# Constant products on the tensor engine around the sums of squares of a decoder step

**Profile.** One profiled execution on the slowest core, in us unless ns is written; L12 is line 12 of the kernel. 1 busy time (PEld: TensorE's weight loads), 2 busy tenths in 40 slices (PEclk: granted clock), 3 DMA queues, 4 the chain that ended last, 5 costly groups with the idle time before them and its releaser, 6 DMA issues.

```text
span 2472.8 us, 41417 instructions
## 1 busy us (share of the span) xinstructions
PE 2192.2 (89%) x16853; PEld 2085.5 (84%) x16853; DVE 1435.4 (58%) x3208; ACT 914.5 (37%) x1183; POOL 463.7 (19%) x412
## 2 busy tenths in 40 slices
PE   6899999999999969856454997978999999999996
PEld 6899999999999959846442445978999999999996
DVE  6655555555555674578886224556555555555556
ACT  3344344444344443211113143334444344344443
POOL 4510000000000160744442011134000000000004
PEclk9999999999999979977775998989999999999999
DMA  7355555555555527388688994433555555555551
GB/s 253 133 185 181 185 175 186 178 181 172 187 187 171 188 85 242 110 274 264 219 267 289 320 330 143 153 123 134 188 175 179 186 177 180 181 186 181 178 186 54
DMA packets 229120, 467.72 MB, mean 189 GB/s; under 512 B 11873, under 2 KB 12770, under 8 KB 228146
## 3 DMA queue, kind: packets, MB, share of 16 engines
q1 hardware_dynamic: 227426, 460.71, 55.4%
q0 software_dynamic: 1504, 4.36, 0.5%
HBM read 456.34 MB, written 8.68 MB: 188 GB/s over the span
## 4 chain that ended last, share of the span: by engine, by line
PE 74%; DVE 11%; DMA 6%; POOL 3%; issue 3%; SPq 2%; ACT 1%; POOLq 0%; DVEq 0%; ACTq 0%
PE ps L446 23%; PE ps L447 23%; PE ps L448 23%; DVE k_cache L1278 7%; DMA k_cache<-win_k 3%; PE ps L687 1%; DMA v_cache<-win_v 1%; POOL acc L1543 1%; SPq L358 1%; DVE y L1146 1%; DMA k_cache<-sb_k 1%; DVE wl L1084 1%; PE ps L699 1%; SPq L357 1%; DVE xl L1096 1%
## 5 line engine op out<-in xcount | busy, mean ns | idle before, releaser
L446 PE MATMUL ps<-xh,wh 128*128 128x264 f32 (+1 forms) x3840 | 1122.2, 292 | 170.3 <-POOL wl L1605 109.8
L1084 DVE TENSOR_TENSOR wl<-raw,wh 128x1024 fp32r<-128x1024 f32 x605 | 749.9, 1243 | 759.5 <-ACT wh L772 759.4
L772 ACT ACTIVATE wh<-raw 128x1024 fp32r<-128x1024 f32 x656 | 690.5, 1058 | 1221.4 <-PE ps L448 990.9
L447 PE MATMUL ps<-xl,wh 128*128 128x264 f32 (+1 forms) x3840 | 1115.0, 290 | 0.0
L448 PE MATMUL ps<-xh,wl 128*128 128x264 f32 (+1 forms) x3840 | 1113.6, 290 | 0.0
L446 PEld LDWEIGHTS ps<-xh,wh 128*128 128x128 f32 x3840 | 749.1, 195 | 184.1 <-POOL wl L1605 114.3
L447 PEld LDWEIGHTS ps<-xl,wh 128*128 128x128 f32 x3840 | 748.0, 195 | 0.0
L448 PEld LDWEIGHTS ps<-xh,wl 128*128 128x128 f32 x3840 | 745.9, 194 | 0.0
L446 PE MATMUL ps<-hh,wh 128*128 128x264 f32 x1408 | 400.0, 284 | 0.0
L448 PE MATMUL ps<-hh,wl 128*128 128x264 f32 x1408 | 399.9, 284 | 0.0
L447 PE MATMUL ps<-hl,wh 128*128 128x264 f32 x1408 | 399.8, 284 | 0.0
(11 more groups left out here) (207 smaller groups left out, 1045.0 us busy)
## 6 DMA issues: line engine op xcount, KB each, us to landing
raw<-w_gu SPq DMA_DIRECT2D x176, 1024.0 KB, 4.9
raw<-w_down SPq DMA_DIRECT2D x88, 1024.0 KB, 5.0
raw<-w_in SPq DMA_DIRECT2D x40, 1024.0 KB, 6.7
k_cache<-sb_k SPq DMA_DIRECT2D x128, 256.0 KB
v_cache<-sb_v SPq DMA_DIRECT2D x128, 256.0 KB
raw<-w_out SPq DMA_DIRECT2D x16, 1024.0 KB, 5.1
raw<-w_mem_kv SPq DMA_DIRECT2D x8, 1024.0 KB, 10.2
k_cache<-win_k SPq DMA_DIRECT2D x16, 384.0 KB
```

The source lines that it names most:

```text
L446: pe.matmul(out, w_hi, rh(k0 + kk), start=first and kk == 0, stop=False)
L447: pe.matmul(out, w_hi, rl(k0 + kk), start=False, stop=False)
L772: act.activation(wh[:, c % UNIT_SLOTS], raw[:, raw_slot, 2 * (c % 2):2 * (c % 2) + 2], ACT.Copy).then_inc(hi_made, 1)
L1084: dve.tensor_tensor(wl[:, c % UNIT_SLOTS], raw[:, (c // 2) % RAW_SLOTS, part], wh[:, c % UNIT_SLOTS].bitcast(F32), ALU.subtract).then_inc( ...
```

**Old kernel.**

| what | value |
|---|---|
| time, median of 3 | 2477.51 us |
| time of the profiled execution | 2474.81 us |
| its span | 2472.8 us |
| TensorE busy | 2192.2 us (89%) |
| VectorE / ScalarE / GpSimd busy | 58% / 37% / 19% |
| mean granted TensorE clock | 0.938 |
| granted clock, 870 to 875, 875 to 885, 885 to 890 us (around the sum of post1) | 0.62, 0.50, 0.67 |
| granted clock, 1640 to 1650, 1650 to 1660 us (around the sum of postm) | 0.80, 0.51 |
| granted clock, 2445 to 2450, 2450 to 2455 us (around the sum of post2) | 0.82, 0.50 |

**Task.**

```python
def rms_norm(x, g):
    xf = x.astype(jnp.float32)
    y = xf * lax.rsqrt(jnp.mean(xf * xf, axis=-1, keepdims=True) + RMS_EPS)
    return (y * g.astype(jnp.float32)).astype(x.dtype)

def ffn_sublayer(x, g_pre, w_gu, w_down, g_post):
    return x + HALF_STEP * rms_norm(swiglu(rms_norm(x, g_pre), w_gu, w_down), g_post)

def mixer_output(x, o_a, o_b, o_m, g_out_a, g_out_b, g_out_m, w_out, g_post):
    ...
    return x + rms_norm(h @ w_out, g_post)
```

**Modification.** Two lists of products of the identity with the cosine table (128x264, float32) are written to a PSUM bank whose content has already been read and is not read again before it is overwritten. 24 products stand ahead of the sum over partitions at post1, postm and post2, 32 behind it at post1 and postm. Ahead of them stands a wait for the earlier blocks of the bank to have been read. The results of these products are not used.

```diff
--- before.py
+++ after.py
@@ -35,6 +35,7 @@
 RAW_SLOTS = 4
 UNIT_SLOTS = 4
 AHEAD = 3
+FIRST_FILL, SECOND_FILL = 24, 32
 CH_MEM = 0
 CH_FFN1 = CH_MEM + 8
 CH_IN = CH_FFN1 + 12 * FF_STEPS
@@ -464,6 +465,11 @@
                           ).then_inc(summed, 1)
 
 
+            def stay_busy(n, bank):
+
+                for _ in range(n):
+                    pe.matmul(ps[bank][:, 0:TOK], ident[:], cosT[:], start=True, stop=True)
+
             pe.wait_ge(first_loaded, 16 * 3)
             pe.transpose(ps[7][:, 0:P], gain_rows[:], ident[:]).then_inc(gains_turned, 1)
             pe.wait_ge(mem_loaded, 32)
@@ -539,8 +545,12 @@
                         gate_up(i + a, v)
                         down(i + (a - 1), a % 2, v + 16)
                 down(FF_STEPS - 1, (FF_STEPS - 1) % 2, u0 - 8 + 24 * FF_STEPS, end=True)
+                pe.wait_ge(y_added[l], 16 + 16 * FF_STEPS - 4)
+                stay_busy(FIRST_FILL, 1)
                 pe.wait_ge(y_added[l], 16 + 16 * FF_STEPS)
                 sum_partitions(("post1", "post2")[l], 0)
+                if l == 0:
+                    stay_busy(SECOND_FILL, 1)
 
             def wait_one(j, s, n):
                 if j == 0:
@@ -734,8 +744,11 @@
                     else:
                         pe.wait_ge(out_read, 4 * (g - 2) + j + 1)
                 group(u_out + 8 * g, TOK, 4 * ((g + 1) % 2), out_done, guard, xl_ready["out"] if g == 0 else None)
+            pe.wait_ge(out_read, 12)
+            stay_busy(FIRST_FILL, 5)
             pe.wait_ge(out_read, 16)
             sum_partitions("postm", 0)
+            stay_busy(SECOND_FILL, 1)
 
             ffn(1, CH_FFN2, "ffn2", lambda j: wait_one(j, rooted, nth("postm")), lambda j: None, lambda: None)
```

**Effect.** The edit cost 0.96% of the run time.

The kernel with the products takes 2500.16 us (median of 6 runs, 2495.12 to 2501.68) against 2477.16 us before (6 runs, 2471.01 to 2481.85): a ratio of 1.0096, 95% interval 1.0076 to 1.0116. The span of its profiled execution is 2498.2 us against 2472.8, 25.4 us longer.

A forecast was written before the change was run, and what follows sets the result against it. At the three places a chain through the last block's squares, GpSimd's sum, root and reciprocal was taken to bound the kernel, not TensorE. 20.1 - 0.5 + 12.0 - 4.5 - 4 = 23 us more: 2500 us, range 2490 to 2507.

The forecast's parts named there:

- What one product costs: Each added full float32 product: two instructions holding the array 0.23 us each, 0.46 us the pair; 24 about 11.0, 32 about 14.7.
- Ahead of the sums: At post1, postm and post2, 24 products overrun TensorE's idle time by 4.5, 7.1 and 8.5 us, 20.1 together.
- Behind the sums: Behind the first two sums, 32 products take 14.7 us against 8.7 idle: 6.0 us each, 12.0 together.
- the shorter sums: The three sums themselves gain, above all the first, 1.22 us at half clock against 0.68: 0.5 us.
- What comes back: Time regained: 4.5 us from first units at full clock and 4 us from VectorE and GpSimd running on.
- VectorE and GpSimd run on meanwhile: These two engines go on working during the added products, which gives back say 4 us.
- The clock's part: First unit of 24 products at full clock: at most 2.9 us back at each of two places, say 4.5.
- The way in which it could have ended faster: At 0.24 us a float32 product nearly all fits the waits; near 2470 us; chance 0.05 for faster by over 0.2%.

The follow-up runs named there:

- the 32 alone: Against the kernel before, only the 32 products behind the sums of post1 and postm are added, none ahead of the sums: 2490.57 us, ratio 1.0048.

**Why the prediction was right.**

The main cause of the longer time: the lists of constant products are longer than the waits that they were put into, and TensorE works its queue in order, so what comes behind a list waits for it. 24 products take 10.68 us where TensorE had waited 6.46, 3.91 and 2.49 us for a sum; 32 take 14.24 us where it had waited 8.7. The kernel with the lists takes 2500.16 us against 2477.16, 1.0096 times as long, and in the profiled executions 24.93 us are lost at the three places. With 13, 8 and 5 products ahead of the sums and 18 behind two of them, so that every list ends inside its wait, it takes 2472.1 us against 2478.26 for the kernel before, timed with it, and the loss is gone.

**What one product costs.** The prediction put a constant product at 0.46 us, from the sum of the same form, each of whose two instructions lasts 0.12 us longer than a short-format (fp32r) product; measured is 0.445 us. The small excess comes from the row it was read from: its median of 0.404 us is over sums at both levels of the clock, while an instruction of the constant product, all at the upper one, lasts 0.386. This was the step that decided, between two prices a factor of two apart: at 0.24 us a product nearly everything would have fitted. That case was built by halving the columns: with products of 132 columns a list of 24 takes 5.40 us, one of 32 takes 7.20, and the kernel is faster than before, 2469.2 us. The Trainium skill, in "FP8 and Floating Point Precision", section "TensorE Precision Notes", says that true float32 takes four passes through the array; the traces agree as far as the ratio goes, 0.445 us for a float32 product against 0.12 us from one fp32r product of the same width to the next, 3.7 times.

**Ahead of the sums.** Forecast were 4.5, 7.1 and 8.5 us of delay for the lists of 24 behind the first feed-forward (post1), the output projection (postm) and the second feed-forward (post2), 20.1 together. The sums start 4.06, 6.61 and 8.03 us later after the last product, 18.7 together. With only the 24 products ahead of the sums the kernel takes 2497.4 us, 19.1 more than before. It could have been that the lists slow the work that the sums wait for. They do not: GpSimd's last addition ends 6.62, 4.07 and 2.64 us after the last product, against 6.60, 4.04 and 2.63 before. Its timeline ahead of the first sum, before and after (start us, duration us, instruction, [idle before]):

```profile
867.45 7.67 POOL L1543 TENSOR_TENSOR acc<-acc,sq 128x264 f32<-128x264 f32 x8 [1.64 <-ACT sq L799]
...
865.67 7.70 POOL L1556 TENSOR_TENSOR acc<-acc,sq 128x264 f32<-128x264 f32 x8 [1.64 <-ACT sq L812]
```

At the third place nothing that TensorE does behind the sum gives anything back: its transposes wait there, and VectorE's 16 scalings (13.37 us, as before) and the last copies pace the end. The chain of work there in the kernel with both lists (start us, duration us, what; L471 is the constant product, L464 the sum):

```profile
2462.82 10.68 PE ps L471 x48
2473.50 0.46 PE ps L464 x2
2473.98 0.49 ACT root L803
2474.49 1.81 DVE r_post L1115
2476.33 13.37 DVE y L1159 x16
```

**Behind the sums.** Forecast were 6.0 us at each of two places, less half a microsecond for the shorter sums. From the start of the sum to the first unit of 24 products of the next weights it was 14.49 us at both, against 9.96 and 9.36 before: 4.53 and 5.13 us, 9.7 together. The overrun is smaller than forecast for two reasons: the list took 14.05 us up to the first unit and not 14.7, and it starts 0.44 us after the start of the sum, while the wait that it fills was counted only from the end of the sum.

**What comes back.** This is the term that was mis-sized: 8.5 us were forecast beside the half microsecond of the sums, 4.5 from the clock and 4 from engines that run on; 0.39, 2.79 and 0.25 us came back, 3.4 together (8.59, 11.74 and 8.03 us of delay at the first unit or the last sum, of which 8.20, 8.95 and 7.78 were left). It went unnoticed in the total, since the overruns, 28.4 us, had been put 3.2 too high (20.1 - 0.5 + 12.0 = 31.6). So two errors nearly cancel: 31.6 - 8.5, or 23.1 us, was forecast, and 28.4 - 3.4, or 25.0 us, is what the profiled executions show, 23.0 the medians. The mechanism was right; that the time came out right to a microsecond is luck.

Of the two parts, "VectorE and GpSimd run on meanwhile" failed. The clock's part came nearly as forecast: from the first product to ScalarE's next weight split, which waits for that unit, it takes 3.37 us at both places in place of 4.64 and 5.75, so 1.27 and 2.38 us, 3.65 together against 4.5. That is already more than the 3.18 us that came back at these two places, so nothing is left for engines that run on. VectorE's timeline, one line before and two after (start us, duration us, instruction, [idle before]):

```profile
890.95 1.23 DVE L1084 TENSOR_TENSOR wl<-raw,wh 128x1024 fp32r<-128x1024 f32 x1 [3.08 <-ACT wh L772]
...
888.68 0.89 DVE L1109 SCALAR_TENSOR_TENSOR xl<-xT,G,xh 128x264 fp32r<-128x264 f32 x2
896.50 1.23 DVE L1097 TENSOR_TENSOR wl<-raw,wh 128x1024 fp32r<-128x1024 f32 x1 [6.94 <-ACT wh L785]
```

and ScalarE's, one line before and one after:

```profile
889.86 1.06 ACT L772 ACTIVATE wh<-raw 128x1024 fp32r<-128x1024 f32 x1 [6.26 <-PE ps L448]
...
895.41 1.06 ACT L785 ACTIVATE wh<-raw 128x1024 fp32r<-128x1024 f32 x1 [10.12 <-PE ps L449]
```

VectorE's next weight split waits for ScalarE's, and that for a unit which TensorE has used up; so VectorE stops at the same instruction as before and waits 6.94 us (3.08 before) until the first unit is through. The scalings behind that split wait with it, though the reciprocal they need had been ready since 880.5 us: VectorE's queue is in order too.

**What the clock gave.** Before, the granted clock was 0.50 from 875 to 885 us; with the lists it is 1.00 there, but the gain is short. Windows of the kernel after (from:to us, length, busy us and instructions of PE, PEld, DVE, ACT, POOL, granted clock, DMA share, GB/s):

```profile
880.00:885.00 5.00, 5.00 (x24) 4.29 (x23) 4.96 (x8) 2.54 (x5) 3.88 (x5) 1.00 0.00 0
...
900.00:905.00 5.00, 3.16 (x24) 2.95 (x24) 5.00 (x6) 2.25 (x4) 4.86 (x6) 1.00 0.32 91
905.00:910.00 5.00, 4.18 (x22) 4.19 (x23) 5.00 (x5) 1.28 (x4) 4.71 (x5) 0.67 0.31 119
```

The first unit runs at 2.4 GHz, but from 905 to 910 us the clock is down again in part (0.67), after a stretch in which VectorE was busy all the time and TensorE for 3.16 of 5 us: VectorE paces this stage. Of the 1.27 us of the first unit 0.39 are left at the next sum. The Trainium skill, in "TensorE: Matmul & The Clock Gate", section "What's actually happening", describes the half-rate clock as the state that TensorE falls into when it is idle and that activity ends; the granted clock of these traces agrees (0.50 in the waits before, 1.00 with the lists in them). What the clock is worth without a delay is shown by the kernel whose lists fit: its first stretch is 1.03 us shorter than before, its second 2.72, and the kernel takes 0.9978 (0.9963 to 0.9993) of the time.

**The way in which it could have ended faster** was the price of 0.24 us a product, with about 2470 us. The condition was not met by the change. With products half as wide, which come near that price (0.225 us), the kernel took 2469.2 us, so the time for that case came out. The way to it was not worked out in the prediction, which had 4 us back against 5 lost and left the rest to a clock held up for longer.

**What to carry to other kernels.**

Work that is put into an engine's wait is free only up to the length of that wait, and the engine cannot break it off: size each list by the shortest time in which its wait can end (here 13, 8 and 5 products at three places, not 24 at each), and price an instruction by the distance to the next one in its own data type, not by a neighbour's. Holding up TensorE's clock in a stretch that another engine paces is worth little, here 0.2 to 0.4% of the kernel with shorter lists; a delay in front of such a stretch stays for the most part (24.9 of 28.4 us here), because the other engine's queue soon waits for TensorE as well.

**What was not expected.**

After a list the clock does not always fall again in the stretch that VectorE paces. With lists cut to the waits it was 0.66 from 1670 to 1675 and from 1680 to 1685 us, behind postm; with the half as wide ones it stayed at 1.00 from 1640 to 1700 us, though TensorE was busy for only 3.4 to 3.5 of every 5 us from 1665 to 1680 us, and the second feed-forward, from its norm's sum to its last product, took 748.19 us instead of 750.84. What decides between the two was not tried.

Between the mixer's sum and the last product before postm, where no list stands, the profiled executions took 717.07 us before and 719.23 after, 731.00 with the 24 alone, 720.98 with the 32 alone, 725.68 with lists cut to the waits and 718.55 with half as wide ones. The runs of one kernel differ by 12 to 15 us (2471.90 to 2484.29 us before, 2466.38 to 2481.24 with lists cut to the waits). So 14 us between two single spans need not come from the lists, and what moves this part was not looked into; the stretches around the lists, measured from event to event, can be compared.
